# Early load order, the spatial bias, the first rotary heads and the alignment of the up-projection's rows in an eight-core encoder layer

**Profile.** The page is one execution under the profiler, slowest core; times in us unless marked ns, Lnnn a source line. Parts: engine busy times, 40 slices in busy tenths (PEclk is TensorE's granted clock), DMA queues, the critical chain, the costliest instruction groups (busy, mean ns, idle before and its releaser), DMA issues.

```text
span 2208.5 us, 36710 instructions; the slowest of 8 cores (2203.9 to 2208.5 us)
## 1 busy us (share of the span) xinstructions
PE 2170.3 (98%) x11605; PEld 1081.4 (49%) x11605; DVE 1486.1 (67%) x3135; ACT 982.8 (45%) x1687; POOL 945.8 (43%) x1642
## 2 busy tenths in 40 slices
PE   6999999999999999999999999999999999999998
PEld 3445444555454545454545586444444444444443
DVE  3566757464656555565646488888888888888873
ACT  5785534233332424141414465555554545454442
POOL 3444435243434343534343354444444444444443
PEclk9999999999999999999999999999999999999999
DMA  9999999985787979787895992111111111111112
GB/s 202 255 233 239 192 182 203 246 269 196 253 209 269 214 242 225 242 222 251 219 260 192 321 223 60 58 39 58 49 58 58 58 58 58 58 58 39 39 36 80
DMA packets 107401, 354.72 MB, mean 161 GB/s; under 512 B 9168, under 2 KB 41552, under 8 KB 86864
## 3 DMA queue, kind: packets, MB, share of 16 engines
q1 hardware_dynamic: 71952, 314.06, 44.5%
q0 software_dynamic: 35264, 38.31, 14.1%
HBM read 318.03 MB, written 94.63 MB: 187 GB/s over the span
## 4 chain that ended last, share of the span: by engine, by line
PE 92%; DMA 4%; DVE 2%; issue 1%; ACT 0%; POOL 0%; SPq 0%; DVEq 0%; ACTq 0%; POOLq 0%
PE pb L767 32%; PE pb L817 27%; PE pb L760 14%; PE pb L847 13%; DMA T<-w_in 2%; PE pb L774 1%; DMA v_scr<-v 1%; PE pb L781 1%; DMA z_scr<-qx 1%; PE pb L999 1%; PE pb L982 1%; PE pb L799 1%; PE pb L985 1%; PE pb L988 1%; DVE st L1313 0%
## 5 line engine op out<-in xcount | busy, mean ns | idle before, releaser
L817 PE MATMUL pb<-HB,WUP 128*128 128x512 bf16 (+1 forms) x3168 | 664.8, 356 | 1.1 <-DVE acc L1438 1.1
L767 PE MATMUL pb<-hT,wbuf 128*128 128x512 bf16 x2304 | 529.6, 379 | 1.6 <-DVE tmp L1341 1.6
L1696 POOL TENSOR_TENSOR actT<-acc 128x128 bf16<-128x128 f32 x704 | 299.3, 456 | 460.7 <-DVE acc L1451 422.2
L1169 ACT ACTIVATE acc<-pb,cb,cw 128x512 f32<-128x512 f32 x352 | 273.7, 779 | 425.4 <-PE pb L817 425.4
L817 PEld LDWEIGHTS pb<-HB,WUP 128*128 128x128 bf16 x3168 | 308.9, 98 | 306.0 <-issue 3.0
L847 PE MATMUL pb<-WDN,actT 128*128 128x512 bf16 x1364 | 344.6, 379 | 0.0
L767 PEld LDWEIGHTS pb<-hT,wbuf 128*128 128x128 bf16 x2304 | 220.7, 98 | 232.0 <-issue 1.7
L1449 DVE SCALAR_TENSOR_TENSOR acc<-pb,cw,acc 128x510 f32<-128x510 f32 x308 | 230.6, 749 | 1.6
L1445 DVE SCALAR_TENSOR_TENSOR acc<-pb,cw,acc 128x511 f32<-128x511 f32 x308 | 228.2, 741 | 0.2 <-issue 0.2
L847 PEld LDWEIGHTS pb<-WDN,actT 128*128 128x128 bf16 x1364 | 131.8, 97 | 156.3
L1444 DVE SCALAR_TENSOR_TENSOR acc<-edge,cw,acc 128x1 f32<-128x1 f32 x308 | 104.9, 341 | 142.2 <-ACT acc L1169 142.1
(11 more groups left out here) (167 smaller groups left out, 2986.2 us busy)
## 6 DMA issues: line engine op xcount, KB each, us to landing
wbuf<-wblk SPq DMA_DIRECT2D x115, 1024.0 KB, 10.1
xb<-x_scr SPq DMA_DIRECT2D x62, 512.0 KB, 4.5
out<-xb SPq DMA_DIRECT2D x31, 512.0 KB, 2.9
sg<-x SPq DMA_DIRECT2D x22, 512.0 KB, 13.6
wup_b<-w_up POOLq DMA_DIRECT2D x11, 1024.0 KB, 22.8
WUP<-wup_b SPq DMA_DIRECT2D x11, 1024.0 KB, 17.1
xr<-x SPq DMA_DIRECT2D x16, 512.0 KB, 8.9
yr<-x SPq DMA_DIRECT2D x16, 512.0 KB, 13.4
```

What stands on the lines that cost most here:

```text
L767: ins = e.matmul(bank(*key), lhsT=w[:, kb, (b % 4) * 128:(b % 4) * 128 + 128], rhs=rhs[:, kb, :], start=(kb == 0), stop=(kb == 7))
L817: ins = e.matmul(up_pair(K)[:, t * 512:t * 512 + 258] if j == 0 else up_bank(K), lhsT=WUP[ch // 4][:, kb, (ch % 4) * 128:(ch % 4) * 128 + ...
L1169: act(out=acc[2 * (p % 2) + half][:], in_=u, func=AF.Identity, bias=cb[:, ch:ch + 1], scale=cw[:, ch, tap:tap + 1])._wait_ge(f_up, K + 1). ...
L1696: ins = tt(out=actT[:, slot[j, i, c4][0], :], in0=acc[2 * (p % 2)][:, c4 // 2, r], in1=acc[2 * (p % 2) + 1][:, c4 // 2, r], op=ALU.mult)
```

**Old kernel.**

| | before |
|---|---|
| median of 3 runs (lowest to highest) | 2208.91 us (2208.43 to 2212.14) |
| the profiled execution: its own time | 2210.14 us |
| the profiled execution: its span | 2208.5 us |
| TensorE matmul busy | 2170.3 us (98%) |
| VectorE, ScalarE, GpSimd busy | 1486.1, 982.8, 945.8 us |
| the chain that ended last, by engine | PE 92%, DMA 4%, VectorE 2% |
| granted TensorE clock, core by core | 0.998 to 1.000 |

**Reference program.**

```python
h = rmsnorm(x, g_pre_mix)
q, k, v, g, u, sv, a_ret, a_sgu = split(h @ w_in)       # 512,512,1024,1024,1024,1024,1024,1024
# retention: 4 heads, dk 128, dv 256, chunks of 128, one scan forward and one backward
q, k = rotary(q), rotary(k) * 128**-0.5
kv = einsum('bhnmd,bhnme->nbhde', k, v * zeta)           # chunk states, scanned as R = decay*R + kv
y_ret = (layernorm(intra + cross, both directions) * silu(g)) @ w_ret_o
# spatial gating: 4 groups of 256 features, positions mixed inside a chunk
sv = layernorm(gelu(sv), sgu_ln_g, sgu_ln_b)
mixed = einsum('gpq,bnqgc->bnpgc', w_spatial, sv) + b_spatial
y_sgu = (gelu(u) * mixed) @ w_sgu_o
x = x + rmsnorm((sigmoid(a_ret)*y_ret + sigmoid(a_sgu)*y_sgu) @ w_out, g_post_mix)
# feed-forward: up 1024 -> 5632, convolution of width 3 over the positions, down 2816 -> 1024
hid = conv3(rmsnorm(x, g_pre_ffn) @ w_up) + conv_b
a, b = split(hid)
x = x + rmsnorm((gelu(a) * b) @ w_down, g_post_ffn)
```

**Change tried.** It does five things. (1) Loads: the chunks are counted from 0, so the third and fourth rows of x (indices 2 and 3) are requested only once the key weights have landed, the fifth once the first half of the value weights has, the next ones once the second half has; TensorE makes the keys of chunks 0 and 1 before it transposes chunk 2. (2) The spatial bias: the product with ones is copied out of PSUM in one piece (VectorE), and the eight biases are made in four steps of two over the later chunks, in place in SBUF. (3) The copy wspT moves from VectorE to ScalarE. (4) The rotation of the first stripe's heads 0 and 1 is done among the last steps of z on VectorE. (5) The rows of HB get 14 leading elements of padding: a row is 528 elements (1056 bytes) instead of 514 (1028), so that column 2, where the up matmuls of the stripes from the second on begin, lies 32 bytes after the row's start. Some small tiles move to the end of the allocation for that, and the spacer tile grows from 16 to 64 elements.

```diff
--- before.py
+++ after.py
@@ -26,7 +26,8 @@
 BLK = ['SV0', 'SV1', 'Q', 'U0', 'U1', 'G0', 'G1', 'AR0', 'AR1', 'AS0', 'AS1', 'SO0', 'RO0', 'SO1', 'RO1', 'WO0', 'WO1']
 COL = {'Q': 0, 'G0': 2048, 'G1': 2560, 'U0': 3072, 'U1': 3584, 'SV0': 4096, 'SV1': 4608,
        'AR0': 5120, 'AR1': 5632, 'AS0': 6144, 'AS1': 6656}
-GAP = 16
+GAP = 64
+HP = 14
 UPG = [0, 2, 3, 4, 5, 0, 1, 2, 3, 4, 5]
 DNP = [0, 5, 11, 16, 22]
 FFN_CAST_AT = [4, 14]
@@ -185,26 +186,26 @@
             PER = STEPS // 4
             NQ = 4 * NJ + 7
 
-            HB0 = sb2("HB_0", [128, 8, 514], BF16)
+            hb0 = sb2("HB_0", [128, 8, 514 + HP], BF16)
             xb = ring2("xb", 3, [128, D])
             qxn = sb2("q_xn", [128, D], BF16)
             stash = sb2("stash", [128, 8, 128], BF16)
             cw = sb2("cw", [128, 2 * NJ, 3])
-            cb = sb2("cb", [128, 2 * NJ])
-            sf = ring2("sf", 2, [128, 2])
-            sd = ring2("sd", 2, [128, 4])
             wu_a = {g: sb2("WUP%d" % g, [128, 8, 512], BF16) for g in (0, 5, 6, 1, 7, 2, 8, 3, 9)}
             jk2 = sb2("jk2", [128, 512], BF16)
             sb2("gap", [128, GAP], BF16)
             actT = sb2("actT", [128, NQ, 128], BF16)
-            HB1 = sb2("HB_1", [128, 8, 514], BF16)
+            hb1 = sb2("HB_1", [128, 8, 514 + HP], BF16)
             acc = ring2("acc", 4, [128, 2, 256])
             wu4 = sb2("WUP4", [128, 8, 512], BF16)
             gpostffn = sb2("gpostffn", [128, D])
             wu10 = sb2("WUP10", [128, 8, 512], BF16)
             WDN = sb2("WDN", [128, NJ, D], BF16)
             edge = ring2("edge", 2, [128, 2 * NJ, 2])
-            HB = [HB0, HB1]
+            cb = sb2("cb", [128, 2 * NJ])
+            sf = ring2("sf", 2, [128, 2])
+            sd = ring2("sd", 2, [128, 4])
+            HB = [hb0[:, :, HP:], hb1[:, :, HP:]]
             WUP = [{**wu_a, 4: wu4, 10: wu10}[g] for g in range(11)]
             yt = [junk[n][:].bitcast(F32) for n in range(2)]
 
@@ -238,6 +239,7 @@
                 return ts_[:, 2 * c:2 * c + 2, :].rearrange("p k t -> p (k t)")
 
             s_aset, s_vset, s_pset, s_z, s_g = sem("s_aset"), sem("s_vset"), sem("s_pset"), sem("s_z"), sem("s_g")
+            s_ct = sem("s_ct")
             p_ht, p_k, p_v, p_kv = sem("p_ht"), sem("p_k"), sem("p_v"), sem("p_kv")
             p_sv, p_q, p_kt, p_wo, p_u, p_g = (sem("p_sv"), sem("p_q"), sem("p_kt"), sem("p_wo"), sem("p_u"), sem("p_g"))
             p_ar, p_as, p_so, p_ro, p_s, p_o, p_yt, p_sp = (sem("p_ar"), sem("p_as"), sem("p_so"), sem("p_ro"),
@@ -364,11 +366,12 @@
             def v_val(r, n):
                 return 4 * n + r + 1 if r < 4 else 2 * r + n + 1
 
-            for r in range(3):
+            for r in range(2):
                 place(('H', r), ALL, v_hT, r + 1)
-            place(('K', 0), ALL, v_rm, 1)
-            place(('H', 3), ALL, v_hT, 4)
-            for r in range(1, 4):
+            for r in range(2):
+                place(('K', r), ALL, v_rm, r + 1)
+            for r in range(2, 4):
+                place(('H', r), ALL, v_hT, r + 1)
                 place(('K', r), ALL, v_rm, r + 1)
             for r in range(4):
                 place(('V', r, 0), ALL, a_v, v_val(r, 0))
@@ -513,15 +516,15 @@
                 e.dma_start(out=lgt, in_=logits[0:1, :].to_broadcast([128, 8])).then_inc(d_const, 16)
                 e.dma_start(out=cv[:], in_=cvec[:, :]).then_inc(d_const, 16)
                 load_x(1)
+                load_cs(0)
+                e.wait_ge(d_kv[0], 16)
                 load_x(2)
-                load_cs(0)
                 load_x(3)
-                e.wait_ge(d_kv[0], 16)
+                e.wait_ge(d_kv[1], 16)
                 load_x(4)
-                e.wait_ge(d_kv[1], 16)
+                e.wait_ge(d_kv[2], 16)
                 load_x(5)
                 load_x(6)
-                e.wait_ge(d_kv[2], 16)
                 load_x(7)
                 load_cs(1)
                 for r in range(NCHUNK):
@@ -866,11 +869,11 @@
                 e.wait_ge(d_ident, 16)
                 htrans(0)
                 htrans(1)
-                htrans(2)
                 e.wait_ge(d_kv[0], 16)
                 key_mm(0)
-                htrans(3)
-                for r in range(1, 4):
+                key_mm(1)
+                for r in range(2, 4):
+                    htrans(r)
                     key_mm(r)
                 e.wait_ge(d_kv[1], 16)
                 for r in range(4):
@@ -1148,6 +1151,9 @@
                     if m >= 4:
                         e.wait_ge(d_rbst[m % 4], 16 * (m // 4))
                     rbf_copy(m, rst[m % 4])
+                    if r == SETUP + 1:
+                        act(out=wspT[:].rearrange("p g q -> p (g q)"), in_=bankt('W')[:, 0:512], func=AF.Identity)._wait_ge(
+                            s_pset, 1).then_inc(s_vset, 1)
                     if r >= LAG:
                         gating(r - LAG)
                 for m in range(NCHUNK - LAG, NCHUNK):
@@ -1326,20 +1332,22 @@
                                     scalar2=sms[m % 2][:], op0=ALU.subtract, op1=ALU.mult)._wait_ge(
                                         g_zrs, 2 * m + 2).then_inc(v_z, 1)
 
-                def rotary(j):
-                    e.wait_ge(d_rp, 32 * (j + 1))
-                    for h in range(4):
-                        n = 4 * j + h
-                        A, B = tmp[2 * ((h + 1) % 2)], tmp[2 * ((h + 1) % 2) + 1]
-                        if h == 0 and j > 0:
+                def rotary(j, h):
+                    n = 4 * j + h
+                    A, B = tmp[2 * ((h + 1) % 2)], tmp[2 * ((h + 1) % 2) + 1]
+                    if h == 0:
+                        e.wait_ge(d_rp, 32 * (j + 1))
+                        if j > 0:
                             e.wait_ge(g_m, 8 * j)
-                        elif h >= 2:
-                            e.wait_ge(v_qa, n - 1)
-                        q_ = bank('Q', j, h)
-                        tt(out=A[:], in0=q_, in1=rope[0][:], op=ALU.mult)._wait_ge(p_q, n + 1)
-                        tt(out=B[0:64, :], in0=q_[64:128, :], in1=rope[1][64:128, :], op=ALU.mult)
-                        tt(out=B[64:128, :], in0=q_[0:64, :], in1=rope[1][0:64, :], op=ALU.mult).then_inc(v_qm, 1)
-                        tt(out=qT[:, h, :], in0=A[:], in1=B[:], op=ALU.add)._wait_ge(v_qm, n + 1).then_inc(v_qa, 1)
+                        else:
+                            e.wait_ge(g_rot, 2 * NCHUNK)
+                    elif h >= 2:
+                        e.wait_ge(v_qa, n - 1)
+                    q_ = bank('Q', j, h)
+                    tt(out=A[:], in0=q_, in1=rope[0][:], op=ALU.mult)._wait_ge(p_q, n + 1)
+                    tt(out=B[0:64, :], in0=q_[64:128, :], in1=rope[1][64:128, :], op=ALU.mult)
+                    tt(out=B[64:128, :], in0=q_[0:64, :], in1=rope[1][0:64, :], op=ALU.mult).then_inc(v_qm, 1)
+                    tt(out=qT[:, h, :], in0=A[:], in1=B[:], op=ALU.add)._wait_ge(v_qm, n + 1).then_inc(v_qa, 1)
 
                 def r_update(m, key, i, d0):
                     if m > 0:
@@ -1370,13 +1378,23 @@
                     tt(out=q4[2], in0=b4[:, :, 0, :], in1=sinb, op=ALU.mult)
                     tt(out=q4[3], in0=b4[:, :, 1, :], in1=cosb, op=ALU.mult).then_inc(v_rm, 1)
 
+                def spatial_bias(g):
+                    e.wait_ge(s_vset, 6)
+                    for b in (2 * g + 1, 2 * g):
+                        ins = stt(out=CT[:, b, :], in0=CT[:, g, :], scalar=gcb[:, b:b + 1], in1=bspb[:, g, :], op0=ALU.mult,
+                                  op1=ALU.add)
+                    ins.then_inc(s_ct, 1)
+
                 e.wait_ge(d_const, 16 * 3)
                 e.wait_ge(s_aset, 1)
                 e.tensor_scalar_add(out=lg[:], in0=lg[:], scalar1=1.0).then_inc(s_vset, 1)
                 e.tensor_scalar_mul(out=lg[:], in0=lg[:], scalar1=-1.0)._wait_ge(s_aset, 2).then_inc(s_vset, 1)
-                for r in range(4):
+                ht(0)
+                ht(1)
+                key_rot(0)
+                key_rot(1)
+                for r in range(2, 4):
                     ht(r)
-                for r in range(4):
                     key_rot(r)
                 ht(4)
                 e.wait_ge(s_aset, 3)
@@ -1389,15 +1407,11 @@
                     if r >= LAG + 2:
                         z_write(r - LAG - 2)
                     key_rot(r)
-                    if r == SETUP + 2:
-                        e.tensor_copy(out=wspT[:].rearrange("p g q -> p (g q)"), in_=bankt('W')[:, 0:512])._wait_ge(
-                            s_pset, 1).then_inc(s_vset, 1)
                     if r == SETUP + 4:
-                        e.wait_ge(s_pset, 2)
-                        for b in range(8):
-                            ins = stt(out=CT[:, b, :], in0=bank('W1')[:, (b // 2) * 128:(b // 2 + 1) * 128],
-                                      scalar=gcb[:, b:b + 1], in1=bspb[:, b // 2, :], op0=ALU.mult, op1=ALU.add)
-                        ins.then_inc(s_vset, 1)
```

(12 more changed lines are left out.)

**Outcome.** Slower: a run takes 0.72% more time than it did.

| | before | after |
|---|---|---|
| median of all executions | 2210.46 us (42; 2207.72 to 2652.2) | 2240.01 us (41; 2211.86 to 2660.36) |
| executions up to 2250 us | 35 | 35 |
| of these at 2207 to 2217 us: number, median | 33, 2209.6 us | 20, 2214.0 us |
| of these at 2240 to 2248 us: number, median | 2, 2244.9 us | 15, 2241.4 us |
| ratio after to before (95% interval) | | 1.0072 (1.0048 to 1.0096) |

The kernel became slower, by 0.7%.

What follows compares the result with a forecast made beforehand. TensorE was taken as the bound, busy 2170.3 of 2208.5 us. Sum: 2208.9 - 2.9 (alignment) - 2.2 (bias) - 0.6 (copy) - 1.0 (heads) = 2202.2, say 2202.5 us, range 2197.5 to 2208.5; start counted 0.

Steps and rivals of the forecast that it cites:

- The new start: Start of the kernel: key weights land sooner, rows 3 and 4 later, same transfer bytes in another order; 0, give or take 2 us.
- The earlier rotary heads: First stripe's rotation: the first rotary heads hold the queries back 1.6 us; doing them earlier should return 1.0 us.
- Closer matmuls in the feed-forward part: Up matmuls read rows 4 bytes off; period 2.60 us against 2.591 us, over 308 periods 2.9 us gained.
- The bias and the copy wspT: State product waits 2.6 us for the spatial bias, 0.9 us for the copy; 2.2 and 0.6 us should return.
- such a gain is kept: Behind the waits TensorE is busy without a gap to the second stage's end, so the time returned stays gained.
- The strongest way to the other side: Alignment costs nothing, late rows 3 and 4 add idle time and lower the clock: 2211 us; slower had chance 0.07.

**Why the prediction was wrong.**

The prediction was 2202.5 us, faster with a chance of 0.64; measured was a ratio of 1.0072 (1.0048 to 1.0096), a median of 2240.01 us against 2210.46 us.

The main cause is the new start: the late requests of the rows and the keys of chunks 0 and 1 ahead of the transposes of chunk 2. It raises the share of executions near 2241 us, some 27 us above the others, from 2 in 35 to 15 in 35. With the start alone added to the kernel before they were 7 of 11 (3 of 24 before on that chip); with the whole change less the start, none of 8; with the start kept and the rotary part taken out, 6 of 8 on the same chip (chance would do that in under 1% of such counts). The group's 27 us are made between about 72 and 229 us: in the one such execution that was profiled a pair of cores was granted 0.81 of the clock there and reached the end of the first stage at 355 us, the other cores at 325 to 327 us. Over the executions up to 2250 us the mean is 13.9 us higher (2226.0 against 2212.1); 4.1 us of that are the common executions (2214.2 against 2210.1, means), the rest the larger group.

Step by step ("the end of the first stage" is the start of its last 64 matmuls, "the rest" the time from there to a core's end):

- **The new start: 0, give or take 2 us.** This is the step that failed. The argument was that the chain hangs on transfers whose bytes stay the same in another order. With the start changed alone, the first stage ended 4.7 us later in the mean (330.5 against 325.7 us), and on seven of eight cores the rest took 1880.2 to 1880.8 us, as before. With the whole change TensorE waited 6.55 us for the third row on the slowest core and was granted 0.50, 1.2 GHz, from 30 to 40 us. With the start alone TensorE's first state products, which have the same place in its list in both kernels, began 10.4 us later than before; the waits behind the stores of the values v, up to about 77 us, hid about half of that, and 4.9 us were left at the seventh group of these products. So the hiding was real and too small. The second group, 27 us where it comes, was not foreseen at all.
- **The earlier rotary heads: 1.0 us returned of the 1.6 us that the queries wait.** Wrong in sign. With the heads moved alone, the rest was 3.0 to 8.2 us longer by core. The wait for the queries was read as the rotation being late in VectorE's queue. In fact VectorE had stood 6.0 us for a store of z, the normalised spatial values that it makes ahead of the rotation; in every profiled execution with the heads in their old place TensorE's wait is that one less 4.4 to 4.5 us, and none where VectorE waits less. Moving the heads takes nothing from it. Instead head 0 waits for its table of sines and cosines ahead of the last z steps, GpSimd waits for the last of these, and its products then keep VectorE's last addition for 6.7 us instead of 1.8 us. TensorE waits 2.0 to 6.0 us for that, and on the slowest core it runs its next 8 matmuls at the low clock, 3.62 us in place of 1.89 us. The Trainium skill ("SBUF — State Buffer", section "SBUF: two separate sides") says that a VectorE instruction with two inputs in SBUF and a GpSimd operation that reads SBUF exclude each other from a shared port pair, each for its whole instruction. The trace agrees in part: before, an addition that met a product was done once that product was over, 1.77 us. After, the addition did not get in between any two of six products that start 1.12 us apart, more than the wait for one instruction. Six products ran without a gap before too; why the addition was shut out for all six after is open.
- **Closer matmuls in the feed-forward part: 2.9 us.** Right: the alignment alone gave 3.1 us on each of four cores (1877.1 against 1880.2 us for the rest), the period of 8 up and 4 down matmuls going from 2.60 to 2.59 us. That the size came out so close has some luck in it: the excess of 0.009 us was taken from times shown to 0.01 us. The price is also not that of rows 4 bytes off alone: with rows of 1028 bytes the eight rows start 4, 8, 12 and so on up to 32 bytes past a boundary of 32, if the first row starts at one.
- **The bias and the copy wspT: 2.2 and 0.6 us returned.** Nearly right in sum: the wait for the bias fell from 2.6 to 1.1 us and the one for the copy went from 0.9 us to none, 2.4 us against 2.8. Without the new start the first stage ended 2.7 us earlier than before (323.0 against 325.7 us). The claim that such a gain is kept was wrong: VectorE then stood 4.2 to 10.3 us for the store of z, and the rest was 9.4 to 12.5 us longer than with the alignment alone.
- The strongest way to the other side named idle time at the start and a falling clock, 2211 us. That mechanism is the first half of what happened; a slower kernel had a chance of 0.07.

In the common executions the start is not alone. In the mean of the eight cores profiled the first stage ended 1.1 us later and the rest was 2.1 us longer than before. For the slowest core (core 6) it adds up: end of the first stage 1.8 us earlier than before (326.36 against 328.16 us), alignment -3.1 us, and 10.3 us lost around the first rotation, together +5.4 us, 2213.8 against 2208.4 us. The 10.3 us are what is left over in this sum, and they are not the moved heads' alone: VectorE waited 7.4 us for the store of z there, which with the heads in their old place would have cost a wait of 3.0 us, an estimate by the difference of 4.4 us above.

What stays open is why the start brings the stretches at 0.81. Its halves were tried apart: 5 of 10 with the engines' order alone, 4 of 9 with the late loads alone, 3 of 24 before on that chip; the first would come by chance in some 3% of such counts and the second in 7%, so the second can't stand by itself. Common to all kernels that show many is that TensorE's work between 60 and 80 us has become dense. The records of matmuls there are 95 to 108 on the cores of these kernels that kept the full clock, and 72 to 89 before and without the new start. Core 6, after, before, and without the new start (us, PE busy and matmuls, granted clock, DMA share, GB/s):

```profile
60.00:80.00 20.00, 18.07 (x95) 1.00 1.05 280
```

```profile
60.00:80.00 20.00, 13.97 (x72) 0.99 1.05 312
```

```profile
60.00:80.00 20.00, 15.46 (x79) 1.00 1.04 274
```

The waits on the stores of v had broken the work up there. That this density sets off the lower clock is argued, not shown: no run changed the density alone, and later stages are as dense at 1.00. The Trainium skill ("TensorE: Matmul & The Clock Gate", section "Seeing it yourself") describes a peak-current limiter that grants 13/16, 0.8125, once a third core of a die runs dense matmuls, for the whole die and as long as the load lasts. The level agrees with the 0.81 here. The extent doesn't: it was a pair of cores while the other pair of the same die had 1.00, for some 157 us, and it ended while the load went on.

**What to carry to other kernels.**

A wait names the engine that came last, not the reason why it was late. Before work is moved to shorten it, look at what that engine itself waited for; here it was a store, and moving the rotation ahead could not shorten that. Moving work earlier in one engine's queue delays all that stands behind it, and what it waits for comes along, so follow the queue to the engines behind. A gap that a slow transfer leaves in a stage may cost less than the idle time and low clock that its removal puts elsewhere. A change at the very start must be judged by the distribution of many executions, since one profile of the common kind can't show a second group.

**What the runs showed of the hardware that was not expected.**

- A third level of TensorE's granted clock, 0.81, held by two neighbouring cores from 72 to about 229 us while the other six had 1.00; 226 matmuls in 50 us against 274.
- Matmuls of 512 bf16 columns whose rows start 32 bytes into 1056-byte rows instead of 4 bytes into 1028-byte rows: 3.1 us less over 2464 of them, 1.3 ns each.
- A VectorE addition of two SBUF operands that began 0.8 us into the first of six back-to-back GpSimd products took 6.70 to 6.72 us on all eight cores after and on all eight of the kernel without the new start. Before, with six products back to back as well, additions that began 0.07 us ahead of a product took 1.76 to 1.80 us on all eight cores.
- The wait of VectorE for one store of z, 0 to 10.3 us by core and run in nearly the same code, decides how long TensorE waits at the first rotation: its wait is that one less 4.4 to 4.5 us.
